# S5 outputs inside the MLP product, and MLP products inside the normalization of a diffusion layer

### Which function is being tuned?

```python
h = layer_norm(x) * (1.0 + mod[:, 1]) + mod[:, 0]
v = jax.nn.gelu(y_f + y_b)                      # S5 outputs of both directions
v = v * jax.nn.sigmoid(v @ w_glu + b_glu)
merged = sigmoid(g_a) * (v @ w_proj_a) + sigmoid(g_b) * (pooled @ w_proj_b)
tm = merged @ w_out + b_out
x = layer_norm(DEEPNORM_ALPHA * x + mod[:, 2] * tm, ln1_g, ln1_b)
h2 = layer_norm(x) * (1.0 + mod[:, 4]) + mod[:, 3]
f = jnp.square(jax.nn.relu(h2 @ w_mlp1 + b_mlp1)) @ w_mlp2 + b_mlp2
x = layer_norm(DEEPNORM_ALPHA * x + mod[:, 5] * f, ln2_g, ln2_b)
```

### Which lines change?

`y(1)` moves into Prompt's w2: w2 runs in two groups of four token tiles, and from its sixth step on one eighth of `y(1)` follows each of eight steps, in two banks of its own, from one operand buffer in place of four. The loads of the transposed outputs and of gate and normalization rows stand earlier. Prompt's last four normalizations move under Sample's glu. Sample's J takes its tiles in two groups, with 16 w1 products between their transposes, squared by ScalarE; GpSimd makes the sums of the residual. Weight tiles get 13 semaphores in place of 10, and some others are merged.

```diff
+J_BEGIN = (list(range(8)), [0, 1, 2, 3, 6, 7, 8, 9])
+J_LAG = (0, 1)
...
+def w1_order(hf):
+
+
+    if hf == 0:
+        return [(m, th) for m in range(32) for th in range(2)]
+    return [(m, th) for th in range(2) for m in range(16)] + [(m, th) for m in range(16, 32) for th in range(2)]
...
+            for step in range(16):
+                banks, turn = (0, 1, 2, 3, 4, 5), step
+                if step % 4 == 0:
+                    use("w2", 0, step, step + 4)
+                if Y_AT <= step < Y_AT + 8:
+                    banks, turn = (6, 7), 0
+                    use("Y", 1, 2 * (step - Y_AT), 2 * (step - Y_AT) + 2)
...
-           [mp.put("s5wS%d" % i, [128, 4, 8, 128], BF16, at(32 + 8 * i)) for i in range(4)]]
+           [mp.put("s5wS", [128, 4, 8, 128], BF16, at(108))]]
...
+                e.wait_ge(kept_s, 32)
+                e.wait_ge(w0_out, 16)
+                for gb in range(8):
+                    load_y(1, gb)
+                e.wait_ge(w2_tile, 4)
+                for gb in range(0, 8, 2):
+                    load_v(1, gb)
+                e.wait_ge(w2_tile, 5)
+                ld(hTr[1][:], dr.hs, hs_in)
                 e.wait_ge(*full_at("w2", 0, 15))
-                for gb in range(4):
-                    load_y(1, gb)
-                for gb in range(8):
-                    if gb + 4 < 8:
-                        load_y(1, gb + 4)
-                    if gb % 2 == 1:
-                        load_v(1, gb - 1)
+                ld(pbT2[:], dr.pbs, pbs_in)
                 e.wait_ge(*full_at("Y", 1, 15))
-                ld(hTr[1][:], dr.hs, hs_in)
-                ld(pbT2[:], dr.pbs, pbs_in)
                 load_gate(1, 1, gb1[1], gb1_in)
+                load_gate(1, 0, gate1[1], g1_in)
+                ld(ln1[1][:], dr.ln1.partition_broadcast(128), ln1_in)
...
+        def add_out(lo, hi):
+
+            for tb in range(lo, hi):
+                for w in range(2):
+                    e.wait_ge(*free_at("out", 1, 2 * tb + w))
+                e.wait_ge(xa1_made, 8 + tb + 1)
+                e.tensor_tensor(out=xj[1][tb][:], in0=xj[1][tb][:], in1=tmpr[1][tb % 2][:], op=ALU.add).then_inc(r_made, 1)
+
+        load_to(tile_no[1, "w1", 2] + 1)
+        add_out(0, 4)
+        load_to(tile_no[1, "w1", 4] + 1)
+        add_out(4, 8)
...
+            else:
+                w1(0, 16)
...
+                for grp in range(2):
+                    for ks in range(4):
+                        if grp == 0:
+                            e.wait_ge(*weight_in((hf, "w2", 4 * w + ks)))
+                        wv = weight_view((hf, "w2", 4 * w + ks))
+                        for tb in range(4 * grp, 4 * grp + 4):
+                            b = fill("w2", hf, 8 * w + tb) if ks == 0 else bank("w2", hf, 8 * w + tb)
+                            for k in range(8):
+                                t = e.matmul(b[:], lhsT=hid[:, 8 * ks + k, tb * 128:(tb + 1) * 128], rhs=wv[:, k, :], start=(ks == 0 and k == 0), stop=(ks == 3 and k == 7))
+                            if ks == 3:
+                                filled(t, "w2", hf, 8 * w + tb)
+                        if grp == 1 and ks < 3:
+                            t.then_inc(w2_tile, 1)
+                        step = 8 * w + 4 * grp + ks
+                        if hf == 0 and Y_AT <= step < Y_AT + 8:
+                            y(1, step - Y_AT, step - Y_AT + 1)
...
+                if hf == 1 and it in (2, 4, 7, 10):
+                    sd("F", 0, 4 + (2, 4, 7, 10).index(it))
...
+                if hf == 1 and 8 <= s < 12:
+                    for it in range(4 * s - 32, 4 * s - 28):
+                        w1(1, it)
+                        squared(1, it)
...
+            if hf == 0:
+                y(1, 0, 7)
+                sd("F", 0, 0)
+                sd("F", 0, 1)
+                y(1, 7, 8)
+                sd("F", 0, 2)
+                sd("F", 0, 3)
+                e.wait_ge(w2_tile, 4)
+                for gb in range(1, 8, 2):
+                    load_v(1, gb)
...
+        def last_tiles(it):
+
+            for tb, at_ in ((4, 0), (5, 2), (6, 5), (7, 8)):
+                if it == at_:
+                    e.wait_ge(f_step, 16)
+                    stats("F", 0, tb, xf[0][tb])
+            for tb, at_ in ((4, 2), (5, 5), (6, 8), (7, 11)):
+                if it == at_:
+                    scales("F", 0, tb)
+            for tb, at_ in ((4, 4), (5, 7), (6, 10), (7, 13)):
+                if it == at_:
+                    last_affine(0, tb)
...
+            for s in range(begin[7] + lag + 4):
+                if s in begin:
+                    tb = begin.index(s)
+                    tr = tmpr[hf][tb % 2]
+                    if tb >= 2:
+                        e.wait_ge(r_made, 8 * hf + tb - 1)
                     for w in range(2):
                         c = slice(512 * w, 512 * w + 512)
-                        b = got("out", hf, 2 * s + w)
-                        evicted(e.tensor_tensor(out=tr[:, c], in0=b[:], in1=gate1[hf][:, c], op=ALU.mult), "out", hf, 2 * s + w)
-                    e.wait_ge(*free_at("out", hf, 2 * s))
-                    e.wait_ge(*free_at("out", hf, 2 * s + 1))
-                    e.wait_ge(xa1_made, 8 * hf + s + 1)
-                    e.tensor_tensor(out=xj[hf][s][:], in0=xj[hf][s][:], in1=tr[:], op=ALU.add).then_inc(r_made, 1)
-                    e.wait_ge(r_made, 8 * hf + s + 1)
-                    stats("J1", hf, s, xj[hf][s])
-                if 1 <= s < 9:
-                    scales("J1", hf, s - 1)
-                if 2 <= s < 10:
-                    tb = s - 2
+                        b = got("out", hf, 2 * tb + w)
+                        evicted(e.tensor_tensor(out=tr[:, c], in0=b[:], in1=gate1[hf][:, c], op=ALU.mult), "out", hf, 2 * tb + w)
+                    if hf == 0:
+                        e.wait_ge(*free_at("out", hf, 2 * tb))
+                        e.wait_ge(*free_at("out", hf, 2 * tb + 1))
+                        e.wait_ge(xa1_made, 8 * hf + tb + 1)
+                        e.tensor_tensor(out=xj[hf][tb][:], in0=xj[hf][tb][:], in1=tr[:], op=ALU.add).then_inc(r_made, 1)
...
+                if s - lag in begin:
+                    tb = begin.index(s - lag)
+                    e.wait_ge(r_made, 8 * hf + tb + 1)
+                    stats("J1", hf, tb, xj[hf][tb])
```

More of the change, by code:

```diff
@@ L17 @@
 ZB = 4
-NWSEM = 10
+NWSEM = 13
+Y_AT = 5
 NXA = 8
@@ L247, in bank_order @@
             pooling(1)
+        if hf == 1:
+            use("w1", hf, 0, 16)
         use("J", hf, 8, 16)
@@ L250, in bank_order @@
             use("gt", 0, 1, 2)
-        use("w1", hf, 0, 64)
-        use("w2", hf, 0, 16)
+        use("w1", hf, 16 * hf, 64)
+        if hf == 0:
[6 more added lines that the diff above has]
+                    use("Y", 1, 2 * (step - Y_AT), 2 * (step - Y_AT) + 2)
+            banks, turn = (0, 1, 2, 3, 4, 5, 6, 7), 6
+        else:
+            use("w2", hf, 0, 16)
     return order
@@ L265, in build_program @@
     bub = mp.put("bub", [128, 512], F32)
+    YgS = mp.nc.alloc_sbuf_tensor_at("YgS", [128, 8, 128], BF16, offset=mp.at - 2048)
     bias = mp.put("bias", [128, 136], F32)
@@ L336, in build_program @@
     pq = [mp.put("pq%d" % i, [128, 512], BF16, at(90 + i)) for i in range(2)]
-    Yg = [[mp.put("Yg%d_%d" % (hf, i), [128, 8, 128], BF16, at((56, 64)[hf] + 2 * i)) for i in range(2)] for hf in range(2)]
+    Yg = [[mp.put("YgP%d" % i, [128, 8, 128], BF16, at(56 + 2 * i)) for i in range(2)], [YgS]]
     vT = [mp.put("vT%d" % hf, [128, 8, 1024], BF16, at((92, 16)[hf])) for hf in range(2)]
@@ L343, in build_program @@
     hTr = [mp.put("hTr0", [128, 8, 1024], BF16, at(0)), mp.put("hTr1", [128, 8, 1024], BF16, at(32))]
-    gate1 = [mp.put("gate1_%d" % hf, [128, D], F32, at((16, 56)[hf])) for hf in range(2)]
+    gate1 = [mp.put("gate1_%d" % hf, [128, D], F32, at((16, -24)[hf])) for hf in range(2)]
     gb1 = [mp.put("gb1_%d" % hf, [128, D], F32, at((20, 112)[hf])) for hf in range(2)]
-    ln1 = [mp.put("ln1_%d" % hf, [128, 2, D], F32, at((24, 48)[hf])) for hf in range(2)]
-    tmpr = [[mp.put("tmpr%d_%d" % (hf, i), [128, D], F32, at((60, 64)[hf] + 4 * i)) for i in range(2)] for hf in range(2)]
+    ln1 = [mp.put("ln1_%d" % hf, [128, 2, D], F32, at((24, -32)[hf])) for hf in range(2)]
+    tmpr = [[mp.put("tmpr%d_%d" % (hf, i), [128, D], F32, at((60, -20)[hf] + 4 * i)) for i in range(2)] for hf in range(2)]
     xj = [[mp.put("xj%d_%d" % (hf, i), [128, D], F32, at((48 + 4 * i if i < 3 else 56 + 4 * i) if hf == 0 else (4 * i if i < 4 else 80 + 4 * i))) for i in range(8)] for hf in range(2)]
@@ L373, in build_program @@
     wy_out, k_out, v_out = [sems(n, 2) for n in ("wy_out", "k_out", "v_out")]
-    lam_in, bmat_in, cmat_in, small_in, bub_in, ident_in, identb_in, band_in, cvec_in, st_in = [
-        sem(n + "_in") for n in ("lam", "bmat", "cmat", "small", "bub", "ident", "identb", "band", "cvec", "st")]
+    lam_bub_st_in, bmat_in, cmat_in, small_in, ident_in, identb_band_in, cvec_in = [
```

(179 more changed lines are left out.)

8 lines of the change are left out of this document (2 added, 6 removed).

### What did one profiled run look like?

One profiled execution on the slowest core, in us unless ns is written; L12 is line 12 of the kernel. 1 busy time (PEld: TensorE's weight loads), 2 busy tenths in 40 slices (PEclk: granted clock), 3 DMA queues, 4 the chain that ended last, 5 costly groups with the idle time before them and its releaser, 6 DMA issues.

```text
span 1405.6 us, 20492 instructions; the slowest of 8 cores (1389.6 to 1405.6 us)
## 1 busy us (share of the span) xinstructions
PE 1064.3 (76%) x6666; PEld 552.4 (39%) x6666; DVE 812.2 (58%) x1492; ACT 466.9 (33%) x666; POOL 307.2 (22%) x356
## 2 busy tenths in 40 slices
PE   0377358476799697669988996659999229999994
PEld 0344244265444343334433444524443124444442
DVE  7893677730466979757777409213364973342356
ACT  4365476252433121367762000222211144430000
POOL 2553747903102500000030200310050000023000
PEclk9998579755799899789998997579999669999997
DMA  8846664999585368535453437688515415446315
GB/s 201 176 125 184 148 160 97 191 205 257 161 173 102 77 132 212 131 118 140 81 104 92 90 61 217 188 229 177 103 35 131 112 68 147 78 76 149 61 31 90
DMA packets 84072, 186.50 MB, mean 133 GB/s; under 512 B 40128, under 2 KB 46080, under 8 KB 75520
## 3 DMA queue, kind: packets, MB, share of 16 engines
q0 software_dynamic: 17344, 78.43, 32.0%
q1 hardware_dynamic: 57376, 91.11, 22.6%
q10 hardware_dynamic: 9248, 15.67, 3.2%
HBM read 219.29 MB, written 40.08 MB: 185 GB/s over the span
## 4 chain that ended last, share of the span: by engine, by line
PE 53%; DVE 24%; issue 9%; DMA 7%; ACT 3%; SPq 2%; DVEq 1%; ACTq 1%; POOL 0%; POOLq 0%
PE psum L772 28%; PE psum L1059 11%; PE psum L985 4%; PE psum L1050 4%; DMA s5wP<-u 2%; PE psum L766 2%; SPq L452 2%; DVE T1S L1634 2%; DVE lnsJ L1403 2%; DVE xj L1423 1%; DVE xj L1421 1%; DVE xj L1694 1%; DVE lnsJ L1404 1%; DVE psum L1580 1%; DMA v<-Yg 1%
## 5 line engine op out<-in xcount | busy, mean ns | idle before, releaser
L772 PE MATMUL psum<-h2T,wring 128*128 128x512 bf16 x1024 | 221.6, 379 | 0.3 <-ACT h2T L1094 0.3
L1059 PE MATMUL psum<-wring,hid 128*128 128x512 bf16 x768 | 169.8, 385 | 12.4 <-DVE hid L1724 12.4
L772 PEld LDWEIGHTS psum<-h2T,wring 128*128 128x128 bf16 x1024 | 100.1, 98 | 121.1 <-issue 1.2
L1724 DVE TENSOR_TENSOR hid<-rl 128x512 bf16<-128x512 f32 x80 | 72.8, 918 | 86.3 <-ACT rl L1365 86.3
L1365 ACT ACTIVATE rl<-psum,bias 128x512 f32<-128x512 f32 x128 | 87.4, 686 | 93.2 <-PE psum L772 87.8
L1059 PEld LDWEIGHTS psum<-wring,hid 128*128 128x128 bf16 x768 | 75.9, 99 | 106.3 <-issue 18.4
L641 POOL DMA_DIRECT2D wring<-w x32 | 17.0, 531 | 457.6 <-PE psum L772 294.3
L772 PE MATMUL psum<-hTP,wring 128*128 128x512 bf16 x384 | 94.9, 396 | 5.1 <-DVE vgT L1654 2.4
L1740 DVE TENSOR_TENSOR rl<-psum,gate 128x512 f32<-128x512 f32 x32 | 22.0, 688 | 119.4 <-PE psum L1059 82.7
L1082 ACT ACTIVATE lnsA<-lnsA,epsT 128x1 f32<-128x1 f32 x32 | 8.7, 292 | 230.0 <-DVE lnsA L1406 228.9
L985 PE MATMUL psum<-vT,wring 128*128 128x512 bf16 x256 | 59.4, 397 | 18.4 <-DMA vT<-v 18.4
(11 more groups left out here) (210 smaller groups left out, 1997.9 us busy)
## 6 DMA issues: line engine op xcount, KB each, us to landing
wring<-w POOLq DMA_DIRECT2D x32, 1024.0 KB, 9.8
wring<-w_ada POOLq DMA_DIRECT2D x12, 1024.0 KB, 15.6
xsl<-xin SPq DMA_DIRECT2D x16, 512.0 KB, 9.2
xj<-xin SPq DMA_DIRECT2D x128, 64.0 KB, 3.5
x1s<-xj SPq DMA_DIRECT2D x16, 512.0 KB, 3.0
xf<-x1s SPq DMA_DIRECT2D x16, 512.0 KB, 8.6
yout<-xf SPq DMA_DIRECT2D x128, 64.0 KB, 2.0
wy<-WYb ACTq DMA_DIRECT2D x16, 256.0 KB, 3.3
```

The costliest lines, as they stand in the source:

```text
L772: t = e.matmul(b[:], lhsT=wv[:, k, cols], rhs=rhs[:, k, ts], start=(k == 0), stop=(k == nk - 1))
L1059: t = e.matmul(b[:], lhsT=hid[:, 8 * ks + k, tb * 128:(tb + 1) * 128], rhs=wv[:, k, :], start=(ks == 0 and k == 0), stop=(ks == 3 and k == 7))
L1724: e.tensor_tensor(out=hid[:, m, th * 512:(th + 1) * 512], in0=r[:], in1=r[:], op=ALU.mult).then_inc(hid_made, 1)
```

### How fast was the old version?

| | before |
|---|---|
| median of 3 runs | 1405.93 us (1405.44 to 1507.98) |
| profiled execution, its own time | 1406.67 us |
| span of its slowest core (core 1) | 1405.6 us |
| TensorE (PE) busy | 1064.3 us, 76% |
| VectorE (DVE) busy | 812.2 us, 58% |
| ScalarE (ACT) busy | 466.9 us, 33% |
| GpSimd (POOL) busy | 307.2 us, 22% |
| products of w2 in four weight tiles (L1059) | 768 in 169.8 us |
| chain that ended last | TensorE 53%, VectorE 24%, issue 9%, DMA 7% |

### Did it help?

Run time went down by 1.2%.

The kernel takes 1390.01 us after the change, 1405.87 us before: a ratio of 0.9884, 95% interval 0.9862 to 0.9907. It is faster by 16 us, not by the 63 us that were forecast. The ratio leaves out the executions in which the cores of one die showed a lower granted clock and took longer. The profiled executions are compared on core 1, the slowest before (1405.6 us; after, 1386.8 us against 1388.5 us of the slowest core).

A forecast was written before the change was run, and what follows sets the result against it. TensorE was taken as the bound, standing half idle at two places; 1406 - 38 (S5 outputs' stretch) - 25 (behind Sample's out projection) = 1343 us, 8 times in 10 between 1320 and 1370.

The forecast's parts named there:

- the first place: Between Prompt's second MLP product and Sample's gate product: of 73 us some 35 stay, 38 us saved.
- 5 us until the transposed outputs have landed: Before Sample's gate product: TensorE's remaining wait for the transposed S5 outputs, put at 5 us; 18.4 us before.
- weights beside the operand loads: In Prompt's second MLP product: weights load beside S5 operand loads of about 1 MB per step; 10 us of new waits.
- 20 us in place of 36.55 us: S5 products between steps of Prompt's second MLP product: 36.55 us at clock 0.53 becomes 20 at that stretch's full clock.
- 10 us of operand waits: S5 steps in Prompt's second MLP product: one operand buffer, each load landing within one step; 10 us new waits in all.
- Of 73 us: Stretch from Prompt's second MLP product to Sample's gate product: 36.55 us S5 products, rest mostly waits; some 35 us stay.
- The place behind the out projection: Behind Sample's out projection, 82 us with 30.86 us of TensorE work: 25 us saved of the 45.4 and gate row.
- the bank waits and ScalarE's queue of squares that were feared: Behind Sample's out projection: squares and normalization steps queue, first group's transposes await out tiles' banks; limits saving to 25 us.
- 38 + 25 = 63 us: Whole kernel: 38 us saved before Sample's gate product, 25 us behind its out projection; 1406 becomes 1343 us.
- The forecast's way to the other side: Rival: eight S5 steps wait some 5 us each, normalization chain ends last, lower clock; about 1385 us; within 2%: 0.06.

### Why was the prediction wrong?

- **The main cause.** Moving Sample's S5 outputs into Prompt's second MLP product (the first place) gained nothing, because the wait behind them grew from 18.4 to 41.0 us (core 1): their 64 transposing transfers may only start at step 13 of 16, and there the change had put 5 MB of other rows beside them, with stores of Prompt's outputs behind these, while GpSimd's queue loads the projections' weights. With the rows (and so the stores behind them on their queue) and the weights held back until the transposed outputs had landed, and no other edit, the wait fell to 0.8 to 3.1 us over the cores and the kernel took 1350.5 us, a ratio to before of 0.9611 in place of 0.9884. That is 38 us of 1404, most of the 47 us between forecast and measurement.
- **The step that failed.** The forecast counted "5 us until the transposed outputs have landed", and named no measurement for the 5. It came to 34.4 to 41.0 us over the cores (16.0 to 20.2 us before the change). The forecast named weights beside the operand loads and nothing beside these transfers: the rows that the change itself issues there cost some 19 us (held back alone: 1370.9 us), the weights some 15 us (held back alone: 1372.5 us). With both away 5 us would have been enough. The change also moved the issue of half of the transfers from GpSimd's queue to ScalarE's, which the forecast did not price: with them back on GpSimd's queue, ahead of the weights, the kernel took 1357.5 us.
- **The S5 products inside the MLP product.** Forecast were 20 us in place of 36.55 us, and 10 us of operand waits. The operand waits came to 10.7 us. The products cost more: with them TensorE was busy 143.86 us in that stretch, where the MLP products alone had taken 112.7 us, so 31 us were added. The granted clock was 0.92 of full over the stretch, against 0.98 in the product before. Five of the eight blocks of S5 products took 2.8 us each, which makes 22 us for eight, near the forecast; the three behind a wait for operands took 4.8, 3.8 and 3.4 us, and the steps of 32 MLP products right behind them 8.5, 9.2 and 8.0 us in place of 7.1 us. The first of them ran at a granted clock of 0.50 (1.2 GHz), behind 5.91 us of idle time. So the operand waits cost twice, once as waits and once, some 8 us in all, in the rate of what followed.
- **The first place in one sum.** Of 73 us the forecast kept 20 + 10 + 5 = 35. Core 1 has 31 + 10.7 + 41.0 = 83 us.
- **The wait before the second MLP product.** It was not in the sum: TensorE waited 10.0 us for the last hidden values before, and 12.0 to 18.3 us after. The change lets GpSimd add the bias rows of four tiles earlier, in the middle of VectorE's scan. The trace shows what that does (below); with the part behind the out projection alone, where those additions stand as before, the wait was 10.0 to 10.2 us. No run moved the additions alone, so this share, 2 to 8 us, is read from traces.
- **The place behind the out projection was right**, and a little larger than forecast. From out to Sample's second MLP product core 1 took 179.1 us in place of 210.0 us: 30.9 us against 25 us. With this place alone the kernel took 1375.9 us, 28 us faster than before and faster than with the whole change; the bank waits and ScalarE's queue of squares that were feared cost little (4.27 us before the second group's transposes).
- **The sum.** Forecast 38 + 25 = 63 us. On core 1 the first place cost 10.6 us, and 2.2 us more in the gate product, where Prompt's normalizations had moved; the second gave 30.9 us. Over the eight cores the first place cost 3.8 us on average, the gate product 2.9 us more, and the longer wait ahead of the second MLP product 5.2 us. The forecast's way to the other side, some 1385 us, was named with operand waits of 5 us at each of eight steps, the normalization chain and a lower clock as its reasons. The time came out near it, but mainly by the wait for the transposed outputs, which it did not name: that it came near was luck.
- **With the skill.** The Trainium skill, "DMA: Bandwidth & Descriptors", section "Queues, rings and completion order", says that each DMA engine takes the queues with work in turn, a packet at a time. The traces fit this, though they do not show the turns themselves: the same transfers land in 10.0 us (median) beside the other queues' work and in 3.6 us without the rows and the projections' weights, and ScalarE's queue, which issues half of them, takes 0.78 us for one issue in place of 0.45 us.

### What carries over to other kernels?

When work is moved so that an idle stretch of one engine closes, list what else is issued in the time that the moved work's last transfer needs to land, and hold back what is needed later: here one wait on each of two queues was worth 38 us. A load that is "issued early" can take its time from the load that is needed next, as the rows did here. A gain that fails to show in a change of two parts is best looked for by timing one part alone.

### What did the runs show of the hardware that was not expected?

A GpSimd addition of 128x1024 f32 elements holds some of VectorE's operations for as long as it lasts. The timeline of the kernel after, core 1, around the start of the second MLP product:

```profile
729.95 0.29 DVE L1708 TENSOR_TENSOR T2S<-RS,BB 128x128 f32<-128x128 f32 x1
730.01 4.78 POOL L740 TENSOR_TENSOR xf<-xf,gb 128x1024 f32<-128x1024 f32 x2 [4.03 <-DMA xf<-x1s]
730.35 2.25 DVE L1710 TENSOR_TENSOR T1S<-T1S,T2S 128x128 f32<-128x128 f32 x1
732.70 2.24 DVE L1714 TENSOR_TENSOR RS<-T1S,ZS 128x128 f32<-128x128 f32 x1
735.04 0.29 DVE L1707 TENSOR_TENSOR T1S<-RS,AA 128x128 f32<-128x128 f32 x1
```

Two scan operations of 0.29 us took 2.25 and 2.24 us, one for each of the two additions. The Trainium skill, "GPSIMD Engine Reference", section "1. Specifications", says that GpSimd shares its SBUF interfaces with VectorE, with contention where VectorE's instruction has two SBUF inputs; these operations have two, and the trace agrees.

The kernel before has the same at another place. Four additions in a row (timeline, core 1) hold the making of a hidden tile, 0.69 us elsewhere, through all four of them:

```profile
719.27 9.27 POOL L715 TENSOR_TENSOR xf<-xf,gb 128x1024 f32<-128x1024 f32 x4
719.49 9.61 DVE L1724 TENSOR_TENSOR hid<-rl 128x512 bf16<-128x512 f32 x1 [0.78 <-ACT rl L1365]
```

VectorE makes the last hidden values after this, and TensorE waits 10.0 us for those. How much of that wait the additions make is not shown: no run moved them.
